# A limit of four gathers in flight from the twelfth tile of the second expert table on

**Trace summary.** How to read it: one execution, slowest core, us unless ns; L and a number is a source line. 1 busy time by engine, 2 the same in 40 slices (tenths; PEclk the granted TensorE clock), 3 DMA queues, 4 the chain that set the end, 5 groups by cost and what they waited for, 6 DMA issues and landing times.

```text
span 606.4 us, 6666 instructions; the slowest of 8 cores (603.4 to 606.4 us)
## 1 busy us (share of the span) xinstructions
PE 421.7 (70%) x2834; PEld 159.8 (26%) x2834; DVE 186.8 (31%) x375; ACT 62.1 (10%) x132; POOL 169.8 (28%) x203
## 2 busy tenths in 40 slices
PE   0499999997767965665566566595456557389774
PEld 0333367675412442001002002021311000053211
DVE  2610000000012220000002001948899999820002
ACT  0202010000113301200001001370210000020000
POOL 4021111211211121111111211320476879507200
PEclk9997989999968995557555756687657885569778
DMA  8999999999999999999999999999999999999991
GB/s 242 336 320 347 331 327 347 341 342 344 327 336 350 346 337 339 327 343 345 343 343 344 325 344 344 344 345 340 315 340 345 345 340 313 350 338 339 337 324 68
DMA packets 29645, 199.45 MB, mean 329 GB/s; under 512 B 4989, under 2 KB 5261, under 8 KB 5393
## 3 DMA queue, kind: packets, MB, share of 16 engines
q0 software_dynamic: 27648, 193.18, 93.8%
q1 hardware_dynamic: 864, 5.51, 2.9%
q10 hardware_dynamic: 1104, 0.35, 0.3%
HBM read 206.92 MB, written 0.26 MB: 342 GB/s over the span
## 4 chain that ended last, share of the span: by engine, by line
DMA 54%; PE 25%; issue 11%; DVE 8%; ACTq 1%; ACT 1%; DVEq 0%; POOLq 0%
DMA ring<-in_peer_v,second_table_rows 8%; DMA ring<-in_battn 8%; DMA ring<-in_gate 7%; DMA ring<-in_v 7%; DMA ring<-in_pleg 7%; DMA ring<-in_wout 7%; DMA ring<-in_wq 6%; PE ps L564 6%; PE ps L645 6%; DVE x_rows L1426 4%; DMA ln_in_cols<-in_ln_in 4%; PE ps L618 3%; PE ps L621 2%; PE ps L578 1%; PE ps L919 1%
## 5 line engine op out<-in xcount | busy, mean ns | idle before, releaser
L564 PE MATMUL ps<-ring,x_t 128*32 128x512 f32 x480 | 79.2, 761 | 40.5 <-DVE bias L1380 29.4
L1426 DVE SCALAR_TENSOR_TENSOR x_rows<-ring,x_rows 128x2048 f32<-128x2048 f32 x32 | 73.2, 2287 | 0.6
L564 PE MATMUL ps<-ring,probs 128*32 128x512 f32 x256 | 47.5, 835 | 30.9 <-DMA ring<-in_wq 16.0
L645 PE MATMUL ps<-x_t,ring 128*128 128x256 f32 x256 | 57.3, 382 | 5.4 <-DMA ring<-in_k 5.3
L547 POOL DMA_INDIRECT ring<-in_peer_v,second_table_rows x32 | 50.4, 1574 | 29.8 <-PE ps L564 16.0
L645 PEld LDWEIGHTS ps<-x_t,ring 128*128 128x128 f32 x256 | 48.0, 190 | 17.7 <-DMA ring<-in_k 8.1
L537 POOL DMA_INDIRECT ring<-in_peer_u,first_table_rows x24 | 41.0, 1706 | 39.3 <-DVE first_table_rows L1356 24.5
L564 PE MATMUL ps<-ring,own_t 128*32 128x512 f32 x256 | 39.6, 719 | 7.4 <-DMA ring<-in_gate 7.4
L564 PE MATMUL ps<-ring,k_t 128*32 128x512 f32 x128 | 26.3, 922 | 17.9 <-DMA ring<-in_wout 17.9
L564 PEld LDWEIGHTS ps<-ring,x_t 128*32 128x32 f32 x480 | 12.4, 122 | 82.8 <-DVE bias L1380 57.6
L504 POOL DMA_DIRECT2D ring<-in_gate x32 | 16.9, 528 | 59.3 <-PE ps L645 25.3
(11 more groups left out here) (286 smaller groups left out, 450.9 us busy)
## 6 DMA issues: line engine op xcount, KB each, us to landing
ring<-in_gate POOLq DMA_DIRECT2D x32, 1024.0 KB, 39.7
ring<-in_wout POOLq DMA_DIRECT2D x16, 1024.0 KB, 44.8
ring<-in_wq POOLq DMA_DIRECT2D x16, 1024.0 KB, 44.3
ring<-in_pleg POOLq DMA_DIRECT2D x16, 1024.0 KB, 43.6
ring<-in_poolq POOLq DMA_DIRECT2D x13, 1024.0 KB, 39.6
ring<-in_k POOLq DMA_DIRECT2D x8, 1024.0 KB, 34.0
ring<-in_bpool POOLq DMA_DIRECT2D x8, 1024.0 KB, 33.6
ring<-in_v POOLq DMA_DIRECT2D x8, 1024.0 KB, 43.7
```

Of the source, the lines that this page charges most:

```text
L564: r = mm(PS[n * T:(n + 1) * T, bank, :], stationary, RING[:, s, n * QW:(n + 1) * QW], start=start, stop=stop, skip_group_check=True)
L645: r = mm(PS[:, K_BANKS + h // 2, (h % 2) * S:(h % 2 + 1) * S], RING[:, slot_of(unit), c:c + VD], XT[:, k, :], start=(k == 0 and h % 2 == 0 ...
L1426: v.scalar_tensor_tensor(out=PRODUCT, in0=RING[:, slot_of(unit), :], scalar=1.0, in1=XREP, op0=ALU.mult, op1=ALU.mult, accum_out=H[:, j:j ...
```

**Timings so far.**

- time, median of 3 runs: 610.17 us (609.23 to 611.26)
- span of the profiled execution, slowest core: 606.4 us
- spans of the eight cores: 603.4 to 606.4 us
- busy: PE, DVE, ACT, POOL: 70%, 31%, 10%, 28% of the span
- HBM read of the core: 206.92 MB, 342 GB/s over the span
- gathers of the second table: 32, issued from 488.2 to 566.7 us
- issue to landing of these gathers: 19.4 / 31.2 / 32.6 us (min, median, max)

**Computes.**

```python
def one_block(args):
    xb, ib, gb = args                       # tokens, expert ids (t, 128), gates (t, 128)
    ug = jnp.take(u_tab, ib, axis=0)        # first table
    vg = jnp.take(v_tab, ib, axis=0)        # second table
    h = jnp.einsum('td,tkd->tk', xb, ug)
    a = (jax.nn.gelu(h.astype(jnp.float32), approximate=False) * gb).astype(xb.dtype)
    return jnp.einsum('tk,tkd->td', a, vg)

x = layer_norm(ALPHA * x + f + e, ln2_g[i], ln2_b[i])   # f is the retrieval's output
```

**Modification.** From the gather of tile 12 of the second table on, GpSimd waits, beside the wait for a free buffer, until the gather four tiles earlier has landed.

```diff
@@ -80,6 +80,7 @@
 KEEP_FROM, KEEP_TO = 8, 29
 FIRST_TILES = 3
+WIDE, AHEAD = 8, 4
 LENT_FROM = 8
@@ -544,6 +545,8 @@
             for j in range(TILES):
                 n = AT["vexp", j]
                 wait_slot(pool, n)
+                if j >= WIDE + AHEAD:
+                    wait_unit(pool, ("vexp", j - AHEAD))
                 pool.indirect_dma_start(
                     RING[:, n % SLOTS, :], None, a["peer_v"],
                     bass.IndirectOffsetOnAxis(ap=VIDS[:, j:j + 1], axis=0),
```

**Outcome.** Run time stayed within half a per cent, up by 0.31%.

| | before | after |
|---|---|---|
| time, median of 11 runs each, measured together | 611.25 us (608.86 to 612.13) | 612.45 us (611.07 to 614.44) |
| ratio after / before | | 1.0031, 95% interval 1.0019 to 1.0043 |
| span of the profiled execution, slowest core (core 5 in both) | 606.4 us | 609.9 us |
| busy: PE, DVE, ACT, POOL | 70%, 31%, 10%, 28% | 70%, 31%, 10%, 28% |
| idle time of GpSimd ahead of the gathers of the second table | 29.8 us | 56.5 us |

The change costs 0.31%. Measured again, beside a kernel before that took 608.05 us, it had a ratio of 1.0026 (1.0013 to 1.0038). The ratios compare all runs of both kernels and differ a little from the quotient of the medians (here 1.0020).

What follows compares the result with a forecast made beforehand. The prediction took DMA to bound the stretch. A cost of 0 to 1 us and a tail gain of 0 to 2 us nearly cancelled: 610.17 - 0.6 = 609.6 us, range 605.5 to 615.5.

Steps and rivals of the forecast that it cites:

- The DMA bounds the stretch: End of the second table's gathers: DMA is the bound; only 1.11 us of TensorE and the layer norm follow.
- The queue should not run dry: At gather 31's wait, tiles 28 to 30 are still queued, 6.7 us of work; cost about 0 to 1 us.
- The proof of depth drawn from the old trace: Kernel before, ahead of tile 15: 13.50 us without issue, only tiles 12 to 14 outstanding, DMA share still 0.96.
- The gain in the tail: From 590 to 598 us: holding leading DMA engines back may give the laggards bandwidth, 0 to 2 us gained.
- The way to slower that was named: Leading engines run dry at each wait, about 0.3 us on each of 16 tiles, 615 us; slower had chance 0.30.
- The sum of 609.6 us: Whole kernel: 610.17 us less 0.6 us, from terms said to nearly cancel.
- the two terms: Waits during the gathers cost about 0 to 1 us; the tail from 590 to 598 us gains 0 to 2 us.

**Why the prediction was wrong.**

**The main cause.** The change costs 0.31% because its first wait comes too late for the leading DMA engines. On the landing events of core 5 in the kernel before, the fastest of the 16 engines (the first of a gather's 16 landings) runs 12 us ahead of the slowest, about four tiles at 2 to 3 us each. With the change, GpSimd waits for tile 8 to land on all engines (541.6 us) and sends tile 12 at 542.4 us, and its first part lands at 546.8 us; the fastest engine had finished tile 11, its last work, at 539.3 us. From 540 to 550 us the cores move 267 GB/s on the mean, 332 before. That single wait, kept alone with all other gathers free, gave a ratio of 1.0034 (1.0017 to 1.0050), as much as the whole change on the same chip, 1.0026 (1.0013 to 1.0038). Six gathers in flight in place of four took the loss away: 0.9983 (0.9970 to 0.9997). So did a limit that sets in at tile 16 and shrinks step by step from eight gathers to four: 1.0002 (0.9991 to 1.0012).

**The DMA bounds the stretch: right in the main.** The last gather of core 5 landed 2.9 us later than before, of 3.5 us by which its span grew. The other 0.6 us are TensorE's: its last eight matmuls took 1.73 us in place of 1.11. The granted clock was 0.50 (1.2 GHz) from 600 to 602 us, after 1.20 us of work between 596 and 599 us; in the kernel before it was 1.00 (2.4 GHz) there, after 3.40 us of work in the last 4 us. Whether such a lower clock at the end belongs to the change was not settled: the last matmuls ran at a mean clock of 0.50 to 0.63 on one core of eight before, on two after, on one (the slowest) with the single wait and on five when the whole change was run again.

**"The queue should not run dry", cost 0 to 1 us: this step failed.** The prediction took three tiles still queued at each wait, 6.7 us of work at 2.2 us a tile, and set the issue's 0.99 us against it. The 2.2 us were right as a mean for tiles 17 to 31 before the change, but the 6.7 us are the queue of the engine that lands last; the engine that leads by 12 us has none of it. The loss in bytes on core 5 is (344 - 323) x 10 + (329 - 278) x 10 = 720 KB from 530 to 550 us and (346 - 320) x 10 + (333 - 319) x 30 = 680 KB from 550 to 590 us, 4.2 us together at 335 GB/s in place of 0 to 1.

The loss from 550 us on is only half explained. From 550 to 560 us all three kernels with the sudden wait were slow at a share of 0.98 or 0.99, on the mean of the cores (before: 336 GB/s): 316 and 315 with the whole change, 307 with the limit for tiles 12 to 15 alone, 304 with the single wait. With the single wait this was (336 - 304) x 10 = 320 KB a core, beside (340 - 315) x 10 + (332 - 308) x 10 = 490 KB from 530 to 550 us. With six in flight or with the limit in steps the rate was 338 GB/s. So this loss came with the sudden wait and not with the standing limit, though the engines were not idle. What these three kernels have in common is that their engines had just been brought level; that this is why they moved fewer bytes is not shown. From 560 to 590 us the rate was 340 with the single wait and 328 to 330 with the whole change (335 before), so 2 to 4% of rate there may be a price of the standing limit. At two in flight this price is plain: 257 GB/s and a ratio of 1.0331.

**The proof of depth drawn from the old trace: failed.** After 13.50 us without an issue the kernel before still had a share of 0.96, and the prediction estimated that only tiles 12 to 14 were outstanding then. The landing events show that at 545.4 us tiles 10 and 11 had not fully landed either (547.9 and 550.7 us): five were outstanding, and the fastest engine was inside tile 14, the last of them (its part landed at 546.3 us). This stretch showed a depth of five, barely enough, and not of three.

**The gain in the tail, 0 to 2 us: right in kind, and in size by the traces of one core.** The prediction said that some engines finish up to 4.7 us after the others; those 4.7 us are 8 us less the 3.3 us of work that was left, and not a spread. The last tile's landings lie 7.4 us apart before and 4.5 us after on core 5. From 590 us to the last landing it moved 1131 KB before and 2598 KB after; these 1467 KB are 4.4 us at 335 GB/s, but the last landing came only 2.9 us later (600.94 for 598.05), so 1.5 us came back. No pair of runs measures this gain by itself. It does not need the sudden hole: the kernels with six in flight and with the limit in steps had spreads of 4.9 and 3.5 us on the last tile (median of the cores) at ratios of 0.9983 and 1.0002.

**The way to slower that was named** (leaders run dry at each wait, 0.3 us on each of 16 tiles, 615 us) had the mechanism but spread it over all waits, with a lead of three tiles; the lead was about four, and the first wait alone costs as much as all twenty, after which the engines are 2 to 6 us apart on core 5 and the share is 0.99. The sum of 609.6 us had the sign wrong (and its 0.6 us are not the difference of the terms' middles, 1 and 0.5 us): the two terms do not cancel, since what is lost from the first wait on is more than what comes back at the end. The measured 612.45 us lie inside the range because the range also covered this way to slower, not because the sum held.

**The slowest core lost more than the mean.** With one wait the mean span of the eight cores grew by only 0.8 us (604.2 to 605.0, over 21 and 11 runs), but the slowest core's by 2.0 (606.5 to 608.6): the gap between the slowest and the fastest core of a run widened from 4.7 to 7.4 us. The time is that of the slowest. One way to this was seen when the whole change was run again: core 3 moved 379 GB/s while its neighbour, core 2, moved 183, and ended 10.4 us before it. How much of the wider gap comes from such an exchange no run separates.

**What to carry to other kernels.**

A count of transfers in flight is a count on the slowest DMA engine; before limiting it, read from the 16 landing events of one transfer how far the engines lie apart, and keep more than that much work queued behind the transfer that is waited for. Where a limit is wanted to level the engines for the end, set it above the lead (six here, and just enough on most cores) or reach it in steps. A busy share that is as good as full in a stretch with idle issue says nothing on the depth until the outstanding transfers are counted from their landings.

**What the runs showed of the hardware.**

- The 16 DMA engines of a core drift apart on a deep queue of row gathers: on tile 4 and on tile 8 the median of the cores lay between 11 and 14 us in the kernel before and in every variant, single cores between 6 and 18 us. Once they have been made to wait for each other, they stay 2 to 4 us apart (median of the cores) under a limit of four and return to 6.3 us by the last tile without one; in the kernel before, it was 6.5 us on that tile. What makes one engine faster than another was not looked into.
- Neighbouring cores share bandwidth, and one can take a part of what the other leaves. In the second run of the whole change the four pairs moved, from 540 to 550 us, 268 and 317, 183 and 379, 222 and 371, 233 and 318 GB/s, where the kernel before moved 320 to 342 GB/s on every core. The sums of the pairs were 551 to 593 GB/s, 641 to 683 before, so a part of the bandwidth was lost to both. The Trainium skill, "HBM Reference", section "Specifications (TRN2)", says that the two cores of a domain share its bandwidth, that each gets about 358 GB/s when both stream, and more when one does; 379 beside 183 GB/s agrees in kind.
- A busy share near 1 isn't a full rate: from 550 to 560 us core 5 had 1.00 at 346 GB/s before and 0.99 at 304 with the single wait, and from 560 to 590 us 1.00 at 333 before and 0.99 at 319 after.
